# One hybrid decoder layer: the order of the first block's weight splits, one transposed norm row, two value transposes and two square-root tables

## The chip, the cores and the metric

The kernel runs on the 8 cores of one Trainium2 chip, in one launch. Each core has TensorE (PE, the matmul engine, with its weight loads shown as PEld), VectorE (DVE), ScalarE (ACT), GpSimd (POOL) and SyncE (SP), which issues most DMAs; ACT issues some as well. The metric is the device time in microseconds (us) of the slowest core; the time of a kernel is the median over its runs. Durations and starts come from one execution that the hardware profiler recorded on the slowest core (core 7).

## The reference

One layer over 2048 tokens of width 1024, cut to what matters here:

```python
h = rms_norm(x, norm_mix_g)
z = h @ w_in
zs = token_shift(z[..., :RWKV_COLS], mu_shift)        # z + (prev - z) * mu
r, k, v, xw, xa, xg = split(zs)
w = -softplus(-(w0 + tanh(xw) @ w_up)) - 0.5          # "low-rank" products with w_up, a_up
decay = exp(-exp(w));  a = sigmoid(a0 + xa @ a_up);  g = sigmoid(xg) @ g_up
kk = normalised(k * k_k);  k = k * (1 + (a - 1) * k_a)
y = rwkv7_scan(r, decay, k, v, kk, a)                 # state update, token by token, 8 heads
y = group_norm(y) * lnx_g + lnx_b                     # over each head: mean, variance, square root
y = (y + sum(r * k * r_k) * v) * g
att = swa_sink_attention(zq, zk, zv, sinks, rel_bias) # window of 128 keys
x = x + concat(y, att) @ w_out
x = x + square(relu(rms_norm(x, norm_mlp_g) @ w_ff_up)) @ w_ff_down
x = x + rms_norm(p @ ple_proj) * sigmoid(x @ ple_gate)
return rms_norm(x, final_norm_g)
```

## The kernel before

Each core owns 256 tokens, but the scan's state has to come from all tokens ahead of them, so each core walks over 8 blocks of 256 tokens (`pre_block(b)`, b from 0 to 7; the eighth is its own) and then does the rest for its own block alone: the other input features (`rest`), attention and the output of the scan (`mixing`), the output projection, the MLP and the gated embedding (`fin`), and the last norm.

A block makes nine chunks z0 to z8 of 128 features: z0 feeds the low-rank products, z1 to z4 are keys, z5 to z8 values. Everything is done in pairs of a high and a low part: the high part is a rounded copy made by ACT, the low part the difference, and a chunk is 24 multiplications of 128 x 256 (8 slices of the width, each high by high, high by low and low by high). For the tokens this pair is `h_hi`, `h_lo` (`norm_high` on ACT, line 706; `norm_low` on GpSimd, line 1132), for the weights `w_hi`, `w_lo`. The weights are split once, in block 0: `high(i)` on ACT (line 691), `low(i)` on DVE (line 900), for i from 0 to 8.

The list `PRE_STEPS` is PE's order: `z0` ... `z8` in six pieces each, with the low-rank products `lora0` to `lora3` behind z1 to z4 (line 514) and `inv` and `norm` behind z5. Tables (`BLOCK_ACT`, `BLOCK_DVE`, `BLOCK_POOL`) say at which piece each of the other engines takes its steps; a step waits by semaphore for what it needs. A chunk goes from PSUM through `mu` on ACT (line 751) and `zs` on DVE (line 969), and chunk i may start on PE when `zs` of chunk i-2 is done. `lora0` needs the tanh of z0 split into `lz_hi` (ACT, line 772) and `lz_lo` (DVE, line 983); its sigmoids are `sw` and `av` on ACT (lines 778, 785). The squares `kk_sq` (lines 793, 794) feed the 64 small multiplications of `norm` (line 525), whose result DVE turns into `q`. The scan of the decay is `cum` (line 989), its exponentials are on ACT (lines 805, 809), and from them DVE makes `alpha` (line 1008), `kp` (line 1012) and `beta` (line 1016).

`inv_row` (line 458) prepares the next block's token norm: GpSimd takes the reciprocal root of the mean squares of two columns in Newton steps (lines 1148 to 1154), PE turns the result into a row in PSUM, and DVE scales the transposed tokens `xt` with it (`norm_scale`, line 917).

From block 1 on, `weave` puts the tail of block b-1 among the steps of block b: products of the block (line 546 is its first), then a chain of five levels in which DVE adds PE's product (`prep`, line 1068), masks it (1032) and transposes it (1034) for PE's next level (line 580); behind the levels come `inv` (1079) and `q` (660). The last tail runs among the `rest` and `mixing` steps. `MIX` is a table of steps with a place between 0 and 1, sorted by place, which sets the order there for all engines: `vt0` and `vt1` are the transposes of the attention's values on DVE (line 2047; they wait for a DMA that brings `v_raw` back from DRAM), `lg` the logits (2022 and on), `dn`, `pt` the later steps of the softmax, `yq`, `yv`, `yr` the squares, their sums and the square root of the output norm (1837, 2101, 1840).

`own_loads` (line 1971) issues four small loads from ACT: the sinks, a padding column, and the two rows `lnx`. ACT needs another function table whenever the function is not in the one that is loaded (the rows `ACT_TABLE_LOAD`).

## Time and profile before

| what | value |
|---|---|
| median of 3 runs | 864.38 us (863.9 to 898.34) |
| the profiled execution's own time | 863.36 us |
| its span on the slowest core | 861.2 us (cores 851.4 to 861.2) |
| PE busy | 770.3 us, 89% |
| PEld busy | 690.3 us, 80% |
| DVE busy | 492.1 us, 57% |
| ACT busy | 428.3 us, 50% |
| POOL busy | 105.7 us, 12% |
| chain that ended last | PE 70%, DVE 14%, ACT 6%, issue 5%, DMA 2% |

Busy times say which engine works most; they do not say what a wait at one place is worth. For that, one reads the timeline of the place: each row has its start, its length and, in brackets, the idle time ahead of it on that engine and what ended it.

### The profile page before, as it was taken

To read this page: it belongs to the slowest core of one execution; us is meant where nothing else is said; L and a number is where in the kernel's file an instruction comes from. 1 tells how busy PE (TensorE), PEld (TensorE's weight loads), DVE (VectorE), ACT (ScalarE), POOL (GpSimd) and SP (SyncE) were. 2 spreads that over 40 slices of the span, in tenths; PEclk is the share of its full clock that TensorE was granted. 3 is DMA by queue.
4 is the path that set the end of the run, shared out by engine and by line. 5 is a ranking of instruction groups with operands and counts; after the bars stand their busy time and mean duration, and the time that the engine had idled before them with its cause. 6 is when DMAs were issued, how large, how long until landed. Compare 5 with 4: busy or idle time off the path is not lost.

```text
span 861.2 us, 34432 instructions; the slowest of 8 cores (851.4 to 861.2 us)
## 1 busy us (share of the span) xinstructions
PE 770.3 (89%) x15876; PEld 690.3 (80%) x15876; DVE 492.1 (57%) x815; ACT 428.3 (50%) x793; POOL 105.7 (12%) x215
## 2 busy tenths in 40 slices
PE   2788999998998998998998896897689999999995
PEld 2678898887887987987887896786579898989874
DVE  5475465456355466555656645824756565656665
ACT  3783473463563652753734721433556354545465
POOL 0041140140140140131220200112000000000000
PEclk9989999999999999999999998898999999999998
DMA  8721030030030030120022124014345756565751
GB/s 214 191 70 50 4 97 9 4 100 4 4 100 5 4 100 5 28 77 4 3 76 78 56 63 97 3 34 130 119 126 171 209 167 208 173 201 171 223 164 74
DMA packets 49564, 77.88 MB, mean 90 GB/s; under 512 B 4331, under 2 KB 35980, under 8 KB 49420
## 3 DMA queue, kind: packets, MB, share of 16 engines
q1 hardware_dynamic: 47376, 74.84, 29.5%
q8 instruction: 125, 2.05, 1.0%
q10 hardware_dynamic: 2044, 0.84, 0.5%
q14 instruction: 19, 0.16, 0.1%
HBM read 74.41 MB, written 1.64 MB: 88 GB/s over the span
## 4 chain that ended last, share of the span: by engine, by line
PE 70%; DVE 14%; ACT 6%; issue 5%; DMA 2%; SPq 1%; ACTq 0%; POOL 0%; DVEq 0%
PE pre_ps L495 7%; PE pre_ps L580 6%; PE pre_ps L1664 5%; PE pre_ps L496 5%; PE pre_ps L497 5%; PE pre_ps L1667 5%; PE pre_ps L1668 5%; PE pre_ps L1696 4%; PE pre_ps L1699 4%; PE pre_ps L1700 4%; PE pre_ps L642 2%; DVE pre_up L1032 2%; DVE pre_ax L1034 2%; DVE pre_xs L1068 2%; PE pre_ps L553 2%
## 5 line engine op out<-in xcount | busy, mean ns | idle before, releaser
L495 PE MATMUL pre_ps<-pre_h_hi,pre_w_hi 128*128 128x256 f32 x576 | 181.5, 315 | 6.3 <-DVE pre_h_lo L947 3.7
L497 PE MATMUL pre_ps<-pre_h_hi,pre_w_lo 128*128 128x256 f32 x576 | 164.8, 286 | 1.3 <-issue 1.3
L496 PE MATMUL pre_ps<-pre_h_lo,pre_w_hi 128*128 128x256 f32 x576 | 165.0, 287 | 0.8 <-issue 0.8
L495 PEld LDWEIGHTS pre_ps<-pre_h_hi,pre_w_hi 128*128 128x128 f32 x576 | 111.6, 194 | 15.7 <-DVE pre_w_lo L900 4.7
L496 PEld LDWEIGHTS pre_ps<-pre_h_lo,pre_w_hi 128*128 128x128 f32 x576 | 112.3, 195 | 2.3 <-issue 2.3
L497 PEld LDWEIGHTS pre_ps<-pre_h_hi,pre_w_lo 128*128 128x128 f32 x576 | 112.1, 195 | 0.9 <-issue 0.9
L1994 DVE TENSOR_TENSOR w_first<-raw,w_first 128x1024 fp32r<-128x1024 f32 x55 | 67.0, 1221 | 30.2 <-ACT w_first L1783 30.2
L1783 ACT ACTIVATE w_first<-raw 128x1024 fp32r<-128x1024 f32 x55 | 57.9, 1054 | 41.6 <-PE pre_ps L1664 38.5
L580 PE MATMUL pre_ps<-pre_xs,pre_ax 32*32 32x32 f32 x5120 | 57.9, 197 | 22.2 <-DVE pre_ax L1034 14.0
L580 PEld LDWEIGHTS pre_ps<-pre_xs,pre_ax 32*32 32x32 f32 x5120 | 51.1, 108 | 31.7 <-DVE pre_ax L1034 19.6
L751 ACT ACTIVATE pre_shifted<-pre_ps,par 128x256 f32<-128x256 f32 x72 | 33.9, 471 | 69.8 <-PE pre_ps L497 66.2
L1132 POOL TENSOR_TENSOR pre_h_lo<-pre_xt,pre_h_hi 128x256 fp32r<-128x256 f32 x56 | 39.9, 735 | 112.4 <-ACT pre_h_hi L706 112.4
L1068 DVE TENSOR_TENSOR pre_xs<-pre_ps,pre_xs 128x512 f32<-128x512 f32 x32 | 22.1, 690 | 47.4 <-PE pre_ps L580 47.4
L1696 PE MATMUL pre_ps<-act_hi,w_first 128*128 128x256 f32 x168 | 47.6, 283 | 0.0
L1700 PE MATMUL pre_ps<-act_hi,w_first 128*128 128x256 f32 x168 | 47.5, 283 | 0.0
L1699 PE MATMUL pre_ps<-act_lo,w_first 128*128 128x256 f32 x168 | 47.5, 283 | 0.0
L969 DVE SCALAR_TENSOR_TENSOR pre_kz<-pre_ps,pre_omu,pre_shifted 128x256 f32<-128x256 f32 x32 | 14.9, 464 | 56.5 <-ACT pre_shifted L751 56.5
L1664 PE MATMUL pre_ps<-w_first,h_hi 128*128 128x512 f32 x108 | 43.0, 398 | 0.0
L1994 DVE TENSOR_TENSOR w_third<-raw,w_third 128x1024 fp32r<-128x1024 f32 x27 | 33.0, 1221 | 16.9 <-ACT w_third L1783 16.9
L1667 PE MATMUL pre_ps<-w_first,h_hi 128*128 128x512 f32 x108 | 42.5, 394 | 0.0
L1668 PE MATMUL pre_ps<-w_first,h_lo 128*128 128x512 f32 x108 | 42.4, 393 | 0.0
L830 ACT ACTIVATE pre_raw<-pre_ps 128x512 f32<-128x512 f32 x48 | 26.8, 593 | 29.8 <-PE pre_ps L596 29.0
(307 smaller groups left out, 1819.5 us busy)
## 6 DMA issues: line engine op xcount, KB each, us to landing
raw<-in_w_ff_up SPq DMA_DIRECT2D x32, 512.0 KB, 4.1
raw<-in_w_ff_down SPq DMA_DIRECT2D x32, 512.0 KB, 4.0
pre_xt<-in_x_t SPq DMA_DIRECT2D x32, 256.0 KB, 3.2
pre_xt<-in_w_in SPq DMA_DIRECT2D x11, 512.0 KB, 4.6
raw<-in_w_out SPq DMA_DIRECT2D x8, 512.0 KB, 4.9
raw<-in_w_gate SPq DMA_DIRECT2D x8, 512.0 KB, 3.6
pre_kkr<-in_x SPq DMA_DIRECT2D x6, 512.0 KB, 3.8
pre_cum<-in_x SPq DMA_DIRECT2D x6, 512.0 KB, 5.0
```

What stands on the lines that cost most here:

```text
L495: T.matmul(dst, wh, hi[:, k, :], start=(k == 0), stop=False)
L496: T.matmul(dst, wh, lo[:, k, :], start=False, stop=False)
L497: mm = T.matmul(dst, wl, hi[:, k, :], start=False, stop=(k == DK - 1))
L580: mm = T.matmul(ps[sub32(i), Z, h * SUB:(h + 1) * SUB], ax[sub32(i), h, :], xs[sub32(i), h, :], start=True, stop=True)
L1664: mm = T.matmul(dst, ah, wh, start=(first and k == 0), stop=False)
L1667: T.matmul(dst, ah, wl, start=False, stop=False)
L1668: mm = T.matmul(dst, al, wh, start=False, stop=(final and k == 1))
L1696: mm = T.matmul(ps[:, bank, 0:OWN], wh, act_hi[:, k, :], start=(k == 0), stop=False)
L1699: T.matmul(ps[:, bank, 0:OWN], wh, act_lo[:, k, :], start=False, stop=False)
L1700: mm = T.matmul(ps[:, bank, 0:OWN], wl, act_hi[:, k, :], start=False, stop=(k == DK - 1))
L1783: S.activation(w_split[n % 3][0], raw[:, n % 4, :], ACT.Copy).then_inc(w_hi_done, 1)
L1994: V.tensor_tensor(w_split[n % 3][1], raw[:, n % 4, :], w_split[n % 3][0].bitcast(F32), ALU.subtract).then_inc(w_lo_done, 1)
```

## The change

1. In block 0, the weight split `high(3)` on ACT comes one piece later, behind `lz_hi`; `low(2)` on DVE comes behind `zs0`, `low(3)` behind `lz_lo`.
2. `low(0)` and `low(8)` are made by GpSimd instead of DVE.
3. In block 0 alone, `inv_row(1)` moves on PE from behind z5 into z7, behind its fourth piece (18 of its 24 multiplications), and waits for DVE's `q` in place of ACT's `av3`.
4. `own_loads` moves on ACT from block 0 to block 2, ahead of `mu2`.
5. In `MIX`, `vt0` and `vt1` move from 0.266 and 0.270 to 0.298 and 0.345, so behind DVE's first logits (`lg00`, `lg10`).
6. Two square roots of a constant column are added on ACT, whose results nobody reads: ahead of `yq0`, and behind the last sigmoid of the last stage. Each brings the table of the square root in at that place. The tile `eps` becomes 4 columns wide for them.

```diff
-                    if job == "inv" and b + 1 < ALL_BLOCKS:
-                        pe.wait_ge(*pre_act.done(b, "av3"))
+                    if (job, r) == (("inv", 0) if b else ("z7", 3)) and b + 1 < ALL_BLOCKS:
+                        pe.wait_ge(*(pre_act.done(b, "av3") if b else pre_dve.done(b, "q")))
                         inv_row(b + 1)
...
-                Prefix.own_loads(act)
...
+                    if b == 2 and (job, r) == ("z3", 0):
+                        Prefix.own_loads(act)
-                    if b == 0 and job[0] == "z" and r == 2 and 2 <= int(job[1:]) + 2 < len(PRE_F):
+                    if b == 0 and job[0] == "z" and r == (3 if job == "z1" else 2) and 2 <= int(job[1:]) + 2 < len(PRE_F):
                         high(int(job[1:]) + 2)
...
-                    if r == 1:
-                        low(0)
...
+                dve.wait_ge(w_lo_done, 1)
                 low(1)
...
-                    if b == 0 and job[0] == "z" and r == 3 and 2 <= int(job[1:]) + 2 < len(PRE_F):
+                    if b == 0 and (job, r) == ("z1", 2):
+                        low(2)
+                    if b == 0 and job[0] == "z" and r == (4 if job == "z1" else 3) and 3 <= int(job[1:]) + 2 < len(PRE_F) - 1:
                         low(int(job[1:]) + 2)
...
+            def low(i):
+                pool.wait_ge(w_hi_done, i + 1)
+                G.tensor_tensor(w_lo[:, i, :], place_of[i], w_hi[:, i, :].bitcast(F32), ALU.subtract).then_inc(w_lo_done, 1)
+
             def first():
+                low(0)
                 pool.wait_ge(con_in, 16)
                 yield
...
+                    if b == 0 and s == at_piece(6, 3):
+                        pool.wait_ge(w_lo_done, len(PRE_F) - 1)
+                        low(len(PRE_F) - 1)
...
-MIX = [(0.100, "loads"), (0.150, "store_v"), (0.266, "vt0"), (0.270, "vt1"), (0.275, "sc00"), (0.285, "lg00"), (0.300, "ex00"), (0.310, "sc10"),
+MIX = [(0.100, "loads"), (0.150, "store_v"), (0.298, "vt0"), (0.345, "vt1"), (0.275, "sc00"), (0.285, "lg00"), (0.300, "ex00"), (0.310, "sc10"),
...
                         if kind == "yq":
+                            if t == 0:
+                                S.activation(pre.warm[:, 0:1], eps[:, :], ACT.Sqrt)
...
+                            if n:
+                                S.activation(pre.warm[:, 1:2], eps[:, :], ACT.Sqrt)
```

What the change does to the order is shown at three places. The first is PE in block 0, as two pieces of the difference of the two orders (what an instruction waits for stands in brackets). The first is the end of z5 (lines 496, 497), with the norm row (line 458) and the 64 multiplications of `norm` (line 525).

```order
 L496 MATMUL pre_ps<-pre_h_lo,pre_w_hi 128x256
 L497 MATMUL pre_ps<-pre_h_hi,pre_w_lo 128x256
-L458 MATMUL pre_ps<-con,pre_stat 128x128 [waits pre_sum_pool,pre_block_act]
-L458 MATMUL pre_ps<-con,pre_stat 128x128
 L525 MATMUL pre_ps<-pre_heads,pre_be 64x2 [waits pre_block_act]
 L525 MATMUL pre_ps<-pre_heads,pre_be 64x2 x31
```

The norm sums now follow z5 directly. The piece of the same difference from z7 on PE:

```order
 L496 MATMUL pre_ps<-pre_h_lo,pre_w_hi 128x256
 L497 MATMUL pre_ps<-pre_h_hi,pre_w_lo 128x256
+L458 MATMUL pre_ps<-con,pre_stat 128x128 [waits pre_sum_pool,pre_block_dve]
+L458 MATMUL pre_ps<-con,pre_stat 128x128
 L495 MATMUL pre_ps<-pre_h_hi,pre_w_hi 128x256
 L496 MATMUL pre_ps<-pre_h_lo,pre_w_hi 128x256
```

The row has left its place ahead of the norm sums and of all of z6, and stands in z7, where it waits for DVE.

The second place is ACT in block 0 from `mu0` on. `pre_at` is the buffer of weight chunk 3, the first line 767 (768 after) is the tanh. Before:

```order
L751 ACTIVATE pre_shifted<-pre_ps,par 128x256
L767 ACT_TABLE_LOAD
L767 ACTIVATE pre_kkr<-pre_kkr 64x256
L691 ACTIVATE pre_w_hi<-pre_at 128x1024
L772 ACTIVATE pre_lz_hi<-pre_kkr 128x256
L751 ACTIVATE pre_shifted<-pre_ps,par 128x256
```

And in the changed kernel:

```order
L750 ACTIVATE pre_shifted<-pre_ps,par 128x256
L768 ACT_TABLE_LOAD
L768 ACTIVATE pre_kkr<-pre_kkr 64x256
L773 ACTIVATE pre_lz_hi<-pre_kkr 128x256
L691 ACTIVATE pre_w_hi<-pre_at 128x1024
L750 ACTIVATE pre_shifted<-pre_ps,par 128x256
```

`lz_hi` and the split of chunk 3 have changed places.

The third place is DVE in the stage behind the last block, where the value transposes (`v_win`) stood ahead of the level chain. Before:

```order
L1034 STREAM_TRANSPOSE pre_ax<-pre_up 128x512
L1102 TENSOR_TENSOR pre_w_lo<-pre_xt,pre_w_hi 128x1024
L2047 STREAM_TRANSPOSE v_win<-v_raw 128x640 x2
L1068 TENSOR_TENSOR pre_xs<-pre_ps,pre_xs 128x512
L1032 TENSOR_TENSOR pre_up<-pre_xs,con 128x512
L1034 STREAM_TRANSPOSE pre_ax<-pre_up 128x512
L2022 SCALAR_TENSOR_TENSOR logit<-pre_ps,bias 128x320 x2
```

And where the first of them stands in the changed kernel:

```order
L2046 TENSOR_REDUCE small<-logit 128x4
L2050 TENSOR_TENSOR small<-small,pre_own_sink 128x4
L2052 TENSOR_SCALAR small<-small 128x4
L2053 TENSOR_TENSOR small<-pre_own_sink,small 128x4
L2061 STREAM_TRANSPOSE v_win<-v_raw 128x640
L1070 TENSOR_TENSOR pre_xs<-pre_ps,pre_xs 128x512
L1034 TENSOR_TENSOR pre_up<-pre_xs,con 128x512
L1036 STREAM_TRANSPOSE pre_ax<-pre_up 128x512
```

The first transpose now follows the small steps of the first logits, and a level of the chain follows it; the second stands behind the next logits in the same way.

## Rows read from the trace of the kernel before

**Rows 1.** Windows: us, busy us (instructions) by engine, granted clock, DMA share, GB/s.
```profile
30.44:47.60 17.16, 16.13 (x116) 14.45 (x114) 6.51 (x9) 13.63 (x28) 2.16 (x7) 0.90 0.52 122
51.90:58.60 6.70, 6.70 (x77) 6.68 (x74) 5.30 (x10) 4.81 (x10) 1.07 (x2) 0.50 0.27 81
58.70:64.30 5.60, 5.60 (x48) 5.55 (x47) 3.94 (x8) 4.34 (x10) 3.98 (x7) 1.00 0.61 165
...
553.70:560.30 6.60, 6.60 (x115) 5.59 (x103) 4.26 (x14) 3.03 (x11) 1.25 (x1) 0.50 0.01 2
```

**Rows 2.** Timeline of PE, block 0: start, us, engine, line, tiles, idle time before.
```profile
29.78 0.39 PE L514 MATMUL pre_ps<-pre_lz_hi,pre_lora_hi 64*128 64x256 f32 x2 [3.56 <-issue]
...
51.21 0.41 PE L458 MATMUL pre_ps<-con,pre_stat 128*128 128x128 f32 x2 [3.51 <-ACT pre_sw L805]
51.55 1.67 PE L525 MATMUL pre_ps<-pre_heads,pre_be 64*64 64x2 f32 x64
...
64.39 0.69 PE L546 MATMUL pre_ps<-con,pre_al 64*64 64x64 f32 x32
```

**Rows 3.** Timelines of PE and DVE around 530 us, sorted by start.
```profile
527.29 0.53 PE L580 MATMUL pre_ps<-pre_xs,pre_ax 32*32 32x32 f32 x38 [0.20 <-issue]
...
532.15 0.84 DVE L2047 STREAM_TRANSPOSE v_win<-v_raw 128x640 f32<-128x640 f32 x1 [2.48 <-DMA v_raw<-zT]
532.92 0.65 DVE L1068 TENSOR_TENSOR pre_xs<-pre_ps,pre_xs 128x512 f32<-128x512 f32 x1
...
535.10 1.93 PE L580 MATMUL pre_ps<-pre_xs,pre_ax 32*32 32x32 f32 x128 [4.41 <-DVE pre_ax L1034]
```

**Rows 4.** Timelines of ACT and DVE at the output norm.
```profile
605.78 1.28 ACT L1840 ACT_TABLE_LOAD   x1
605.80 0.69 DVE L2101 TENSOR_REDUCE pre_own_sums<-rb 128x8 f32<-128x512 f32 x1 [0.69 <-ACT rb L1837]
607.08 0.30 ACT L1840 ACTIVATE pre_own_sums<-pre_own_sums,pre_own_eps 128x8 f32<-128x8 f32 x1
```

**Rows 5.** Timeline of ACT, block 0.
```profile
23.88 1.06 ACT L691 ACTIVATE pre_w_hi<-pre_bt 128x1024 fp32r<-128x1024 f32 x1 [0.71 <-DVE omka L952]
...
30.44 0.47 ACT L778 ACTIVATE pre_sw<-pre_ps,par 128x256 f32<-128x256 f32 x1 [0.38 <-PE pre_ps L514]
...
34.78 1.60 ACTq L1971 DMA_DIRECT2D pre_own_sink<-in_sinks  x1
...
37.94 0.48 ACT L751 ACTIVATE pre_shifted<-pre_ps,par 128x256 f32<-128x256 f32 x1 [3.52 <-issue]
...
50.15 1.04 ACT L805 ACTIVATE pre_sw<-pre_cum 128x1024 f32<-128x1024 f32 x1
```

**Rows 6.** Timeline of POOL, the last Newton step for block 1.
```profile
50.87 0.19 POOL L1154 TENSOR_TENSOR pre_stat<-pre_stat 128x2 f32<-128x2 f32 x1
```

**Rows 7.** Timeline of DVE, end of block 0.
```profile
53.71 1.16 DVE L1008 SCALAR_TENSOR_TENSOR pre_al<-pre_kkr,pre_sw 128x1024 f32<-128x1024 f32 x1
...
55.92 0.87 DVE L917 SCALAR_TENSOR_TENSOR pre_xt<-pre_xt,par,pre_ps 128x256 f32<-128x256 f32 x2
...
60.51 0.47 DVE L969 SCALAR_TENSOR_TENSOR pre_vz<-pre_ps,pre_omu,pre_shifted 128x256 f32<-128x256 f32 x1
```

**Rows 8.** Groups of instructions on POOL by shape: busy us, mean ns, idle before.
```profile
L2256 POOL TENSOR_TENSOR logit<-logit,small 128x640 f32<-128x640 f32 x4 | 5.0, 1253 | 58.1 <-DVE small L2055 58.1
```

**Rows 9.** Timeline of all engines, 66 to 67 us.
```profile
66.17 1.33 POOL L1132 TENSOR_TENSOR pre_h_lo<-pre_xt,pre_h_hi 128x256 fp32r<-128x256 f32 x2
66.17 0.66 DVE L1019 COPY pre_shifted<-pre_shifted 128x9 f32<-128x9 f32 x1
```

**Rows 10.** Timeline of ACT at the last norm.
```profile
853.15 1.28 ACT L1979 ACT_TABLE_LOAD   x1
```

**Rows 11.** Timelines of ACT and DVE in block 2, chunk z2.
```profile
147.62 0.47 ACT L751 ACTIVATE pre_shifted<-pre_ps,par 128x256 f32<-128x256 f32 x1 [0.87 <-PE pre_ps L497]
...
150.66 0.69 DVE L1068 TENSOR_TENSOR pre_xs<-pre_ps,pre_xs 128x512 f32<-128x512 f32 x1 [1.06 <-PE pre_ps L580]
```

More of the change, by code:

```diff
@@ L294, in prefix_state @@
         stat = sb("stat", [P, 3, ALL_TILES])
-        eps_warm = sb("eps", [P, 2])
+        eps_warm = sb("eps", [P, 4])
         eps, warm = eps_warm[:, 0:1], eps_warm[:, 1:2]
@@ L1200, in prefix_state @@
         (Prefix.ps, Prefix.kz, Prefix.vz, Prefix.av, Prefix.kkr, Prefix.sw, Prefix.cum, Prefix.al, Prefix.be, Prefix.ka, Prefix.q,
-         Prefix.at, Prefix.vt, Prefix.akm, Prefix.x64, Prefix.w_hi, Prefix.w_lo, Prefix.h_mem, Prefix.shifted, Prefix.omu, Prefix.eps) = (
-             ps, kz, vz, av, kkr, sw, cum, al, be, ka, q, at, vt, akm, x64, w_hi, w_lo, h_mem, shifted, omu, eps)
+         Prefix.at, Prefix.vt, Prefix.akm, Prefix.x64, Prefix.w_hi, Prefix.w_lo, Prefix.h_mem, Prefix.shifted, Prefix.omu, Prefix.eps, Prefix.warm) = (
+             ps, kz, vz, av, kkr, sw, cum, al, be, ka, q, at, vt, akm, x64, w_hi, w_lo, h_mem, shifted, omu, eps, eps_warm[:, 2:4])
         Prefix.pe, Prefix.act, Prefix.dve, Prefix.pool = pre_pe, pre_act, pre_dve, pre_pool
```

## The prediction, made before the change was run

> **What bounds the kernel now.** I read the page's busy times first: TensorE (PE) is busy 770.3 of 861.2 us, 89% of the span, and the chain that ended last is 70% PE. Work that leaves another engine is therefore worth nothing by itself; only the stretches where PE waits can pay. So next I looked in PE's timeline for idle time at the places that the diff touches, then at the granted clock there, since PE runs behind a gap at a granted 0.50 (1.2 GHz) for some microseconds: at 0.50 a stretch of 6.70 us held 77 PE records, where 5.60 us at 1.00 (2.4 GHz) held 48 large multiplications, 0.117 us each [rows 1]. The waits lie in the first block (3.56 and 3.51 us [rows 2]), around 530 us, where the level chain's DVE work is late (4.41 us [rows 3]), and at the output norm near 605 us, where a square root is late [rows 4].
>
> In the first block ACT is the engine that sets the pace: between 30.44 us and the end of z5's last square at 47.60 it is busy all the time [rows 1] but for the 3.52 us in which it issues DMAs [rows 5]. PE then stops at the end of z5 and takes the norm row of the next block first, at 51.21 us [rows 2]. That row waits for the root that GpSimd makes in short steps, of which the last ended at 50.87 + 0.19 = 51.06 [rows 6]. So the row, and not the norm sums behind it, holds PE there, and z6 starts only behind both, at half clock.
>
> **Part 1, ACT in the first block.** The four loads of `own_loads` take ACT from 34.78 to 37.94 us: 3.16 us removed from a list without gaps. The step `lz_hi` now stands ahead of a weight split (about 1.04 us, as the activation of the same size at 50.15), so `lora0` can leave about 2 us earlier than 29.78 [rows 2]; but ACT itself, with the same work ahead of `sw0`, can use only the 0.38 us that it idled at 30.44. The wait of 0.71 us at 23.88, for DVE, shrinks as low(0) is no longer DVE's: between 0 and 0.71, as the weights must have landed too; I take 0.35. Together 3.16 + 0.38 + 0.35 = 3.9 us: z5's squares and PE's end of z5 come at 43.8 instead of 47.7 us (51.21 less 3.51). PE could become the later of the two, since it is busy 16.13 of the 17.16 us itself, at a mean clock of 0.90 [rows 1]: from a `lora0` 2.1 us earlier, and with the 1.0 us that it idles in that window closed, its list ends at 47.7 - 3.1 = 44.6 at that clock, and 1.6 earlier (10% of 16.1) if the clock stays full behind a gap of 1.5 instead of 3.56 us. I take 43.8, with 0.8 more as the bound.
>
> **Part 2, the norm row on PE.** Behind z5 the norm sums take 1.67 us [rows 2], to 45.45; z6 takes 24 x 0.117 = 2.8, to 48.25, if the clock is still full; 18 of z7's take 2.1, and the row 0.41: done at 50.8 us. This is later in PE's order but not in time: before, it was done at 51.6. A new wait appears on DVE: its next step in order is the first scaling of the next block's tokens, which needs that row, and behind it are queued the rest of the scaling, kp, beta and zs6. Before, that scaling began at 55.92 and zs6 at 60.51 [rows 7]. DVE's alpha, 1.16 us [rows 7], follows ACT's exponential of 50.15, which now ends at 50.15 + 1.04 - 3.9 = 47.3 [rows 5]; without low(8) behind alpha, DVE is at the scaling by 48.5 and starts it at 50.85, 5.07 us earlier; zs6 follows at 55.4. z8 must wait for zs6, which frees its PSUM, so it begins at about 56.0. PE has finished z7 at 51.6, so it idles 4.4 us. Behind idle times of 3.56 and 4.41 us PE fell to 0.50, so I put z8 at 2.8 us and half of the extra 2.8 on top (bounds 0 and 2.8): it ends at 60.15, where before the next block's work began at 64.39 [rows 2]. **The first block gains 4.2 us, between 2.0 and 5.6.**
>
> **Part 3, two low parts on GpSimd.** No 128x1024 subtraction on GpSimd is in the trace. From 128x640 at 1253 ns [rows 8] it would be 2.0 us, from two of 128x256 at 1.33 [rows 9] 2.7 us. low(0) is hidden behind the token splits of the start; low(8) begins at about 49.4, two activations of 1.04 behind that exponential, ends by 52.1, and is needed at 56. By themselves both cost nothing. Their side effect: beside such a GpSimd subtraction, a DVE copy of nine columns took 0.66 us [rows 9], so DVE may be held while both run, at most from 50.85 to 52.1, 1.25 us of the scaling and kp; I put nothing in the sum.
>
> **Part 4, the value transposes.** DVE waits for two loads of `v_raw`, 2.48 us for the second [rows 3]. Queued behind it is the level chain, with its step L1068 at 532.92 [rows 3]. PE's product for it is done at 527.29 + 0.53 = 527.8, so with the transposes gone it starts 5.1 us earlier. The transposes themselves (0.84 us each) come back later between logit work, ahead of further chain steps, so 5.1 - 1.7 = 3.4 us remain at the chain's end. PE's idle time of 4.41 us shrinks with it. Two stretches at half clock stood there; that from 553.70 is 6.6 us long [rows 1], about 3.3 us more than at full clock. With an idle time gone one may go too: I add 0.6, with bounds of -0.9 and 3.3. **4.0 us, between 2.5 and 6.7.**
>
> **Part 5, root tables.** In the mixing stage the table is loaded at 605.78 (1.28 us), DVE's sum is ready at 605.80 + 0.69 = 606.49, and the root starts at 607.08 [rows 4]: loaded early, the root starts **0.55** sooner (0.6 less an issue). The Trainium skill, "ScalarE: Activation LUTs", section "What ACT_TABLE_LOAD costs", adds to a load of 1283 ns a drain of about 1380 ns; by that page the gain here would be 1.9 us and the time 854.4. The trace agrees with the load's 1.28, but has the root 0.02 us behind it and no gap ahead of it, so it bears out no drain. At the end the load stands at 853.15 directly behind a square on a list without a gap [rows 10]; it only changes places there: 0, within 0.15.
>
> **Part 6, own_loads in block 2.** ACT idles 0.87 us ahead of the step at 147.62 where they now stand [rows 11]. With 3.16 us of issuing that step comes at 149.9 and DVE's step behind it at about 150.85, where the level chain wants DVE at 150.66 [rows 11]: **-0.2 us** (0 to -0.6).
>
> **The rivals.**
> - *The clock holds.* If PE's gaps no longer cost a half-clock stretch: 5.6 in the first block, 6.7 in the rest stage, 0.55 and -0.2: 12.65 us off, 851.7. For it: fewer gaps. Against: the 4.4 us gap of part 2 is new.
> - *z6 and z7 run at half clock.* If PE falls to 0.50 behind z5, where it fell before, 42 multiplications take 42 x 0.117 = 4.9 us more ahead of the norm row, and all of DVE's later steps move by it: the first block gains next to nothing (0.7 with a z8 that follows more closely), 859.3. For it: the window from 51.90 did just that. Against: it followed a gap of 3.51 us which is now under 1.
> - *GpSimd and DVE meet* in low(8), the scaling and kp: 1.25 us lost, 857.1. For it: the stretched copy [rows 9]. Against: low(8) is more than half done when the scaling starts. The Trainium skill, "SBUF — State Buffer", section "Who interferes with whom", speaks against this move too: VectorE and GpSimd share a pair of ports that the first to issue holds for its whole instruction, and VectorE comes into it with `tensor_tensor` only where both inputs lie in SBUF. By that rule kp alone, due at 51.6, would wait until 52.1, and the time would be 856.3; the stretched copy agrees that one can hold the other.
> - *Nothing in the rest stage*: the logits' chain, which the transposes now delay by 1.7 us, becomes what PE waits for: 859.8.
> - *Slower.* The issues in block 2 hold up ACT longer than in block 0. Once the four take over 3.0 us, each further microsecond moves the level chain by one, and from 3.0 + 8.75 = 11.75 us on the change is a loss; at 13 us the time would be 865.6. For it: the first of the four took 1.60 us, three times the others [rows 5], so an issue can stretch. Against: in block 0 all four together took no more than the 3.16.
> - *It does not do as it says*: `lora0` is already late for another reason and ACT waits elsewhere; then parts 1 and 2 fall to under 1 us, near 860.
>
> **How the numbers follow.** 4.2 + 4.0 + 0.55 + 0 - 0.2 = 8.55 us off the profiled run's own 863.36, so 854.8; the median of the three runs, 864.38, is 1.0 above it, so **855.8 us**, with its own range of 852.5 to 859.5 (the sum of all the lower bounds, 2.0 + 2.5 + 0.55 - 0.15 - 0.6 = 4.3, gives 860.1, but they hardly come together). Chances: forecast 0.50; the clock holds 0.13; half clock in z6 and z7 0.13; the meeting of GpSimd and DVE 0.08; nothing in the rest stage 0.11; slower, or not as it says, 0.05. The range from 851 to 861.5 takes in the case in which the clock holds, with 0.7 to spare, and nearly all of the case with nothing in the rest stage (at the first block's lower bound 2.0 + 0.55 - 0.2 are off, 862.0); it leaves out the slower case and what lies outside the bounds. 2% of this kernel is 17.3 us, about what a measurement of it can tell from no change. No case but an unforeseen one goes beyond that on either side: 0.02, 0.96, 0.02.
>
> **What would show it.** Right: z5 ends near 43.8 us and the norm sums follow without a wait; the norm row is done near 50.8 inside z7, and PE waits about 4.4 us ahead of z8, for zs6; block 1's first work is at about 60; DVE shows no wait for `v_raw`, and L1068's third round of the last block starts 9 us earlier on the profile's clock (4.0 from the front, 5.1 here); the output norm's root follows DVE's sum at once. Wrong: a granted 0.50 in z6; a low(8) over 3 us; PE's idle time ahead of 535 us unchanged; a gap ahead of the level chain in block 2.

## The result and the profile after

| | before | changed |
|---|---|---|
| median of 4 runs | 864.14 us (860.89 to 898.34) | 855.43 us (853.93 to 856.35) |
| ratio, 95% interval | 1 | 0.9921 [0.9898, 0.9944] |

The ratio leaves out the run of 898.34 us, 4% above the fastest of before, as a slow one. The change gains 0.8%: within 2%, but the interval is clear of 1. It makes 6.8 us (4.8 to 8.8) of 864.1. The predicted 855.8 us lies 0.4 from the median measured; that is closer than the steps behind it, of which some were mis-sized.

The page of the changed kernel (core 1, own time 853.93 us): the span and the busy times of the engines.

```profile
span 851.8 us, 34436 instructions; the slowest of 8 cores (846.1 to 851.8 us)
...
PE 769.7 (90%) x15876; PEld 690.7 (81%) x15876; DVE 491.8 (58%) x813; ACT 428.6 (50%) x795; POOL 111.6 (13%) x217
```

PE works as long as before; the span is shorter because PE waits less. POOL has 5.9 us more, 4.75 of it in the two low parts (2.36 and 2.39).

PE's timeline in block 0, the rows that answer to [rows 2].

```profile
27.48 0.39 PE L514 MATMUL pre_ps<-pre_lz_hi,pre_lora_hi 64*128 64x256 f32 x2 [1.99 <-issue]
...
44.16 1.11 PE L525 MATMUL pre_ps<-pre_heads,pre_be 64*64 64x2 f32 x64
...
50.33 0.38 PE L458 MATMUL pre_ps<-con,pre_stat 128*128 128x128 f32 x2
...
56.15 0.39 PE L495 MATMUL pre_ps<-pre_h_hi,pre_w_hi 128*128 128x256 f32 x1 [4.74 <-DVE pre_vz L969]
...
60.71 0.69 PE L546 MATMUL pre_ps<-con,pre_al 64*64 64x64 f32 x32
```

The norm sums stand at 44.16 us with no idle time ahead of them, 7.4 earlier than in [rows 2], the norm row later in z7. But z8 (line 495) waits 4.74 us for `zs6`, so at block 1's first products (line 546) 3.7 us are left between these two cores, and 2.6 on the mean of the eight (63.09 to 60.51).

DVE's timeline at the end of block 0, against [rows 7], and after it POOL's `low(8)`.

```profile
47.43 1.23 DVE L1010 SCALAR_TENSOR_TENSOR pre_al<-pre_kkr,pre_sw 128x1024 f32<-128x1024 f32 x1 [0.44 <-ACT pre_sw L806]
...
50.83 0.87 DVE L918 SCALAR_TENSOR_TENSOR pre_xt<-pre_xt,par,pre_ps 128x256 f32<-128x256 f32 x2 [2.17 <-PE pre_ps L458]
51.62 1.43 DVE L1014 TENSOR_TENSOR pre_kz<-pre_kz,pre_cum 128x1024 f32<-128x1024 f32 x1
...
55.62 0.47 DVE L969 SCALAR_TENSOR_TENSOR pre_vz<-pre_ps,pre_omu,pre_shifted 128x256 f32<-128x256 f32 x1
```

```profile
49.58 2.39 POOL L1160 TENSOR_TENSOR pre_w_lo<-pre_raw,pre_w_hi 128x1024 fp32r<-128x1024 f32 x1 [2.58 <-ACT pre_w_hi L691]
```

The new wait is there: DVE stands 2.17 us until PE has the row (line 458). `low(8)` ends at 51.97, ahead of its use.

PE's windows (length, busy time and records of PE, PEld, DVE, ACT, POOL, granted clock, DMA share, GB/s): the stretch up to the norm sums, z6 and z7, and z8.

```profile
28.70:43.80 15.10, 15.10 (x113) 14.22 (x113) 7.33 (x11) 14.63 (x29) 2.31 (x8) 0.89 0.56 164
44.16:50.70 6.54, 6.54 (x111) 6.52 (x111) 4.02 (x7) 6.21 (x10) 3.63 (x6) 1.00 0.10 31
56.10:60.60 4.50, 4.45 (x24) 4.42 (x24) 1.65 (x4) 3.70 (x7) 3.76 (x6) 0.62 0.54 145
```

z6 and z7 run at 1.00, on all eight cores, where [rows 1] have 0.50; behind the gap of 4.74 us z8 runs at 0.62 (0.50 to 0.64 over the cores). In the first window PE is busy all the time: it paces block 0 as much as ACT does.

DVE's timeline in the rest stage, against [rows 3]: the chain's steps (line 1070) and the two transposes (line 2061).

```profile
525.60 0.69 DVE L1070 TENSOR_TENSOR pre_xs<-pre_ps,pre_xs 128x512 f32<-128x512 f32 x1 [1.35 <-PE pre_ps L580]
...
531.37 0.84 DVE L2061 STREAM_TRANSPOSE v_win<-v_raw 128x640 f32<-128x640 f32 x1
532.13 0.65 DVE L1070 TENSOR_TENSOR pre_xs<-pre_ps,pre_xs 128x512 f32<-128x512 f32 x1
...
537.28 0.84 DVE L2061 STREAM_TRANSPOSE v_win<-v_raw 128x640 f32<-128x640 f32 x1
```

Neither transpose waits for `v_raw`, but each now stands directly ahead of chain work. The third round, at 532.13 here, is on a core that came late; on the mean of the cores it starts 8.4 us earlier than before (523.0 against 531.4), where the forecast had 9. On the mean PE's idle time ahead of its products behind that round is gone (3.4 us before). Of the two stretches of 6.8 us at half clock one is left here, from 541.2; PE's windows around it:

```profile
533.00:540.00 7.00, 5.17 (x158) 4.63 (x156) 6.79 (x15) 4.84 (x19) 1.25 (x1) 1.00 0.02 5
540.00:545.00 5.00, 3.65 (x78) 3.35 (x86) 3.53 (x6) 0.60 (x1) 1.25 (x1) 0.62 0.00 0
```

ACT and DVE at the output norm, against [rows 4], by start.

```profile
593.73 1.28 ACT L1847 ACT_TABLE_LOAD   x1
...
597.42 0.69 DVE L2115 TENSOR_REDUCE pre_own_sums<-rb 128x8 f32<-128x512 f32 x1 [0.69 <-ACT rb L1849]
...
598.14 0.30 ACT L1852 ACTIVATE pre_own_sums<-pre_own_sums,pre_own_eps 128x8 f32<-128x8 f32 x1 [0.75 <-DVE pre_own_sums L2115]
```

The root starts 0.03 us behind DVE's sum (597.42 + 0.69 = 598.11), where before it was 0.59 behind (607.08 less 606.49): 0.56 saved, and as much on the mean of the cores.

ACT in block 2, the first and the last of the four loads and the step behind them, against [rows 11].

```profile
140.56 0.35 ACTq L1985 DMA_DIRECT2D pre_own_sink<-in_sinks  x1
...
141.91 0.53 ACTq L1985 DMA_DIRECT2D pre_own_ln<-in_lnx_b  x1
142.54 0.47 ACT L750 ACTIVATE pre_shifted<-pre_ps,par 128x256 f32<-128x256 f32 x1 [1.08 <-PE pre_ps L497]
```

The four take 1.9 us here (140.56 to 142.44), and the step behind them waited for PE at the end. On other cores they take up to 3.9 us (mean 2.6), and on cores 2 and 4 the step behind them waits for nothing else that the profile shows.

### The profile page after: what moved, and what is told of

Same layout as the page of the kernel before. It is cut to its first block, busy times and chain, and to the rows that moved or that the text cites. A ratio compares the mean times of both kernels' runs of the same rounds, so it can differ in the third digit from the quotient of the medians.

```text
span 851.8 us, 34436 instructions; the slowest of 8 cores (846.1 to 851.8 us)
## 1 busy us (share of the span) xinstructions
PE 769.7 (90%) x15876; PEld 690.7 (81%) x15876; DVE 491.8 (58%) x813; ACT 428.6 (50%) x795; POOL 111.6 (13%) x217
## 4 chain that ended last, share of the span: by engine, by line
PE 76%; DVE 13%; issue 5%; ACT 4%; DMA 1%; SPq 0%; ACTq 0%; DVEq 0%
PE pre_ps L495 8%; PE pre_ps L496 6%; PE pre_ps L497 6%; PE pre_ps L580 6%; PE pre_ps L1674 5%; PE pre_ps L1677 5%; PE pre_ps L1678 5%; PE pre_ps L1709 4%; PE pre_ps L1706 4%; PE pre_ps L1710 4%; PE pre_ps L642 2%; DVE pre_up L1034 2%; DVE pre_xs L1070 2%; PE pre_ps L553 2%; DVE pre_ax L1036 2%
## 5 line engine op out<-in xcount | busy, mean ns | idle before, releaser
L580 PE MATMUL pre_ps<-pre_xs,pre_ax 32*32 32x32 f32 x5120 | 55.5, 194 | 18.6 <-DVE pre_ax L1036 9.3
L580 PEld LDWEIGHTS pre_ps<-pre_xs,pre_ax 32*32 32x32 f32 x5120 | 49.3, 105 | 27.3 <-DVE pre_ax L1036 14.6
```

What stands on the lines that cost most here:

```text
L580: mm = T.matmul(ps[sub32(i), Z, h * SUB:(h + 1) * SUB], ax[sub32(i), h, :], xs[sub32(i), h, :], start=True, stop=True)
```

## The experiments

Ratios resolve some 0.3 to 0.4%, about 3 us, while the parts are worth 0.2 to 4. So the parts are read from places in the traces: each number below is the mean over the eight cores of one profiled execution, from starts in each core's timeline. "Sums" is the start of the norm sums, "block 1" and "block 2" that of the first products of the tail woven into that block (line 546). "Chain" is the time from DVE's first chain step in the rest stage to the transpose behind the chain (line 1081), "root" from the same step to the root of the output norm.

The mean span of the eight cores, over the runs behind the ratio and against before on the same chip, varies less than the slowest core's time. By it changed_again is 6.6 us faster than before (5.0 to 8.1), vt_alone 3.0 (1.5 to 4.5) and first_alone 2.5 (1.2 to 3.7).

| kernel | ratio [95%] | sums | block 1 | block 2 | chain | root |
|---|---|---|---|---|---|---|
| before | 1 | 50.67 | 63.09 | 124.08 | 27.31 | 86.03 |
| changed | 0.9921 [0.9898, 0.9944] | 43.64 | 60.51 | 119.79 | 25.45 | 83.15 |
| changed_again | 0.9911 [0.9878, 0.9943] | 43.48 | 60.66 | 120.39 | 25.12 | 82.31 |
| vt_alone | 0.9975 [0.9936, 1.0014] | 51.13 | 63.77 | 124.85 | 25.18 | 83.36 |
| first_alone | 0.9983 [0.9953, 1.0012] | 44.36 | 61.10 | 120.57 | 27.66 | 84.98 |
| row_alone | 0.9968 [0.9925, 1.0011] | 46.99 | 63.69 | 123.83 | 27.59 | 85.54 |
| row_at_z6_end | 0.9900 [0.9872, 0.9929] | 44.00 | 59.53 | 119.69 | 25.90 | 82.84 |
| row_back | 0.9918 [0.9885, 0.9950] | 47.00 | 60.10 | 120.96 | 25.04 | 82.02 |
| own_loads_back | 0.9961 [0.9930, 0.9992] | 45.92 | 62.87 | 122.81 | 24.60 | 81.96 |
| split_order_back | 0.9941 [0.9898, 0.9985] | 46.17 | 62.76 | 123.59 | 24.84 | 81.88 |
| lows_back | 0.9925 [0.9898, 0.9953] | 43.84 | 60.78 | 120.61 | 24.79 | 81.36 |
| vt_later | 0.9932 [0.9903, 0.9960] | 43.84 | 60.96 | 120.94 | 24.47 | 82.96 |
| zs6_early | 0.9938 [0.9904, 0.9971] | 43.81 | 57.12 | 122.29 | 24.76 | 81.76 |
| zs6_early_low_on_dve | 0.9936 [0.9905, 0.9966] | 43.20 | 55.57 | 119.40 | 25.39 | 82.62 |

How far such a mean moves by chance is seen in kernels with the same block 0: at block 2 before and vt_alone differ by 0.8, and changed, changed_again and vt_later by up to 1.2. Their means, 124.5 and 120.4, are what the parts are held against there.

**The value transposes alone** (before, with two numbers of `MIX` changed).

```diff
-(0.266, "vt0"), (0.270, "vt1")
+(0.298, "vt0"), (0.345, "vt1")
```

> The kernel before with only the two value transposes moved later. My theory (part 4 of the prediction): DVE no longer waits for the loads of v_raw, the level chain's third round starts about 5 us earlier and 3.4 us of that remain at the chain's end: about 4.0 us faster than before, a ratio of 0.995. Rival, from the two traces: averaged over the cores, the lead of the changed kernel grew by only 1.9 us between the first round of the last level chain and its end, since the logit work and the transposes now stand ahead of the later rounds: about 2 us faster, 0.998. Second rival: nothing, 1.000, if PE has other work there.

The chain is 2.1 us shorter than in before, the root 2.7 earlier. By the ratio alone the part can't be told from no change.

**The first block alone** (changed, with the transposes back and without the early table loads).

```diff
-(0.298, "vt0"), (0.345, "vt1")
+(0.266, "vt0"), (0.270, "vt1")
...
-S.activation(pre.warm[:, 0:1], eps[:, :], ACT.Sqrt)
...
-S.activation(pre.warm[:, 1:2], eps[:, :], ACT.Sqrt)
```

> The changed kernel with the value transposes back at their old places and without the two added square roots: only the first block's changes and own_loads in block 2. My theory: 4.0 us faster than before (4.2 in the first block less 0.2 in block 2), 0.9954; the lead over before at the start of block 2's tail is what remains at the end. Rival, from the two traces: the lead was 4.3 us there on the mean of the cores and 5.5 us from block 4 on, so something else gains about 1 us in blocks 2 to 4: 5.3 us faster, 0.9939. If that extra lead is chance, this run's trace shows it elsewhere or not at all.

At block 2 it leads the old mean by 3.9 us, and the chain is as long as before: the two halves are apart. The ratio, 0.9983, is less than that lead (0.45%), which would be 0.9955 and lies just inside its interval; by the mean spans the gain is 2.5 us, and 3.7 at most. So it is not shown that the whole lead reaches the end.

**The norm row alone** (before, with the changed kernel's condition).

```diff
-if job == "inv" and b + 1 < ALL_BLOCKS:
-    pe.wait_ge(*pre_act.done(b, "av3"))
+if (job, r) == (("inv", 0) if b else ("z7", 3)) and b + 1 < ALL_BLOCKS:
+    pe.wait_ge(*(pre_act.done(b, "av3") if b else pre_dve.done(b, "q")))
```

> The kernel before with only the norm row moved into z7 on PE. My theory: without the earlier ACT list z5 ends at 47.7 us as before; the norm sums end at 49.4, z6 at 52.2, 18 of z7's at 54.3, so the row is done at 54.7, 3 us later than before, while DVE, with low(8) in its list, reaches the scaling at about 54.5: it starts 1 us earlier than at 55.92, and the time is 0 to 1 us less, 0.999 to 1.000. Rival: the row's wait on PE was itself the cost, and removing that idle time of 3.5 us alone gives the first block's gain: 3.5 us faster, 0.996.

The sums come 3.7 us earlier than in before, but block 2 only 0.6 earlier than the old mean. What PE no longer waits for ahead of the sums it waits for later, ahead of z8 (4.54 us on the mean).

**The row back** (changed, with that condition undone).

```diff
-if (job, r) == (("inv", 0) if b else ("z7", 3)) and b + 1 < ALL_BLOCKS:
-    pe.wait_ge(*(pre_act.done(b, "av3") if b else pre_dve.done(b, "q")))
+if job == "inv" and b + 1 < ALL_BLOCKS:
+    pe.wait_ge(*pre_act.done(b, "av3"))
```

> The changed kernel with the norm row back ahead of the norm sums on PE. My theory, from the trace of the changed kernel: GpSimd's root is ready at 47.0 us, z5 ends at 43.8; PE idles 3.2 us, the row is done at 47.5 and the norm sums at 48.7, q and alpha follow on DVE until 50.4, where the scaling starts: 0.4 us earlier than in the changed kernel. z6 starts 3.5 us later and at half clock, z7 ends near 57, later than zs6, so z8 follows z7 without a gap and at full clock: the start of block 1's work moves by less than 1.5 us, 0.993 to 0.994 against before. Rival: the row's place is what gives the first block its gain, and putting it back costs 3.5 us: 0.996.

PE's timeline in block 0 of row_back (core 0).

```profile
46.02 0.66 PE L458 MATMUL pre_ps<-con,pre_stat 128*128 128x128 f32 x2 [3.50 <-ACT pre_sw L806]
46.61 1.89 PE L525 MATMUL pre_ps<-pre_heads,pre_be 64*64 64x2 f32 x64
...
56.66 0.39 PE L495 MATMUL pre_ps<-pre_h_hi,pre_w_hi 128*128 128x256 f32 x1 [0.32 <-DVE pre_vz L969]
```

The 3.50 us ahead of the row are back, and the gap ahead of z8 is 0.32 instead of 4.74. On the mean of the cores z8 starts 1.4 us later than in the changed kernels (57.03 against 55.67) but runs at a clock of 1.00 instead of 0.6, so block 1 comes 0.5 earlier; block 2 comes 0.6 later. The rival, by which the wait was worth its 3.5 us, fell.

**The loads back** (changed, with `own_loads` in block 0).

```diff
-if b == 2 and (job, r) == ("z3", 0):
     Prefix.own_loads(act)
```

> The changed kernel with own_loads back in block 0 on ACT. My theory: ACT's list is the pace of block 0, so the 3.16 us come back one for one there: z5 ends at 46.9, everything behind it is 3.2 us later, and block 2 is 0.2 us shorter: 3.0 us slower than the changed kernel, 0.9955 against before. Rival: PE's own list, busy 15.1 of 15.1 us between 28.7 and 43.8 in the changed kernel, is as long as ACT's, so without own_loads it was PE that set the end of z5, and less than 2 us come back: 0.994.

PE at `lora3` in own_loads_back (core 7), and its window up to z5's end.

```profile
37.59 0.39 PE L514 MATMUL pre_ps<-pre_lz_hi,pre_lora_hi 64*128 64x256 f32 x2 [2.56 <-ACT pre_av L785]
```

```profile
28.70:46.00 17.30, 14.56 (x176) 13.47 (x176) 7.81 (x11) 14.79 (x31) 3.03 (x8) 1.00 0.31 85
```

Now PE waits for ACT on this core, 2.7 us of this window, with its clock at 1.00 throughout. On the mean it idles 1.8 us between `lora0` and the sums, against 0.3 in the changed kernels; on cores 2 and 3, which spend 6.8 us of that stretch at half clock, it doesn't idle at all. The sums come 2.4 us later than in the changed kernels, block 2 likewise, between what the two theories gave.

**The splits' old order** (changed, with `high` and `low` at the pieces of before).

```diff
-if b == 0 and job[0] == "z" and r == (3 if job == "z1" else 2) and 2 <= int(job[1:]) + 2 < len(PRE_F):
+if b == 0 and job[0] == "z" and r == 2 and 2 <= int(job[1:]) + 2 < len(PRE_F):
     high(int(job[1:]) + 2)
...
-if b == 0 and (job, r) == ("z1", 2):
-    low(2)
-if b == 0 and job[0] == "z" and r == (4 if job == "z1" else 3) and 3 <= int(job[1:]) + 2 < len(PRE_F) - 1:
+if b == 0 and job[0] == "z" and r == 3 and 2 <= int(job[1:]) + 2 < len(PRE_F) - 1:
     low(int(job[1:]) + 2)
```

> The changed kernel with the order of the weight splits as before: high(3) ahead of lz_hi on ACT, low(2) ahead of zs0 and low(3) ahead of lz_lo on DVE. On the mean of the cores the first block's changes brought the start of block 2's tail from 124.5 us (two traces with the old front) to 120.4 (three with the new one), 4.1 us; undone one by one, own_loads cost 2.4 of it, the norm row 0.6 and the two low parts 0.2. My theory: the rest, 0.9 us, is the order of the splits, since PE's list is as long as ACT's once own_loads are gone, so that PE's later lora0 (by 1.0 us for high(3) and about 1.2 for the low parts) holds up the end of z5: 0.9 us more, 121.3. Rival: ACT alone sets the end of z5, and only the 0.4 us that it idles ahead of sw0 come back: 120.8.

PE's timeline in block 0 of split_order_back (core 7), and the window of the changed kernel's first line above.

```profile
28.65 0.58 PE L514 MATMUL pre_ps<-pre_lz_hi,pre_lora_hi 64*128 64x256 f32 x2 [3.56 <-issue]
...
46.15 1.11 PE L525 MATMUL pre_ps<-pre_heads,pre_be 64*64 64x2 f32 x64
```

```profile
28.70:43.80 15.10, 15.10 (x104) 12.80 (x105) 5.62 (x9) 12.23 (x26) 0.82 (x5) 0.83 0.48 141
```

Here ACT has time to spare (12.23 busy of 15.10, against 14.63) and PE none, at a clock of 0.83; between `lora0` and the sums PE idles on none of the eight cores. The sums come 2.6 us later, block 2 3.2. The size expected, 0.9, was too small. On the mean of the cores `lora0` starts 1.75 us later than in the changed kernels (28.66 against 26.91), behind a gap of 3.3 us instead of 1.7, and PE then spends 5.3 us at half clock instead of 2.6, which by an estimate costs it half of the difference, 1.4 us more. The two together are about what comes back.

**Both low parts back on DVE** (changed).

```diff
+if r == 1:
+    low(0)
...
-3 <= int(job[1:]) + 2 < len(PRE_F) - 1:
+3 <= int(job[1:]) + 2 < len(PRE_F):
     low(int(job[1:]) + 2)
...
-dve.wait_ge(w_lo_done, 1)
...
-low(0)
...
-pool.wait_ge(w_lo_done, len(PRE_F) - 1)
-low(len(PRE_F) - 1)
```

> The changed kernel with low(0) and low(8) back on DVE. My theory: low(8), 1.2 us on DVE, falls into the 2.17 us that DVE waits there for the norm row, and kp, held up by 0.2 us beside GpSimd's low(8), gets that back; low(0) costs ACT's high(2) at most 0.5 us, where the landing of the weights held it anyway in part. Together 0 to 0.5 us slower than the changed kernel: block 2's tail starts within 0.5 us of the changed kernel's, 120.1 us on the mean of the cores in its two traces. Rival: each of the two takes its 1.2 us on the path, 1.2 to 2.4 us slower, 0.994 against before.

0.2 us at the sums, block 1 and block 2: this part of the change is worth nothing that can be measured.

**The transposes later still** (changed).

```diff
-(0.298, "vt0"), (0.345, "vt1")
+(0.385, "vt0"), (0.400, "vt1")
```

> The changed kernel with the value transposes still later, at 0.385 and 0.400 in the table, so behind the end of the last level chain, where DVE idles 1.37 and 1.16 us. My theory: what the transposes cost in the changed kernel is the 0.84 us each by which they hold up the last rounds of the chain; here they fall into DVE's idle time: the chain's end comes 1.7 us earlier after its first round (25.4 us from the first round to the transpose in the changed kernel, 27.3 before, so 23.7 here), and the time is 1 to 1.7 us less than the changed kernel's. Rival: behind the chain the logits' steps are what PE waits for, so that what is gained at the chain's end is lost again until the output norm, and the time is the same.

DVE's timeline behind the chain in vt_later (core 2), and PE's at the logits' next product (line 1543).

```profile
546.01 0.71 DVE L1081 STREAM_TRANSPOSE pre_up<-pre_xs 128x512 f32<-128x512 f32 x1
...
548.19 0.83 DVE L2061 STREAM_TRANSPOSE v_win<-v_raw 128x640 f32<-128x640 f32 x1
```

```profile
553.64 1.32 PE L1543 MATMUL pre_ps<-pre_kkr,pre_kz 64*32 64x160 f32 x32 [2.76 <-DVE logit L2043]
```

Both transposes stand behind the chain, which is 0.8 us shorter, and the root comes no earlier (82.96). On the mean of the cores PE's wait behind the chain (line 660) shrinks to 1.0 us, from 3.0 and 2.4 in the changed kernel's two traces, but its wait for DVE's logits grows to 2.8, from 0.7 and 1.0. So the rival held: a shorter chain is worth nothing further here.

**The changed kernel again**, unaltered, for a second trace.

> The changed kernel itself once more, so that the three kernels beside it have it on their own chip. By its four runs the ratio is 0.992 (0.9898 to 0.9944). My theory: the lead comes from the first block (3.5 to 4.3 us at the start of block 2's tail) and from the transposes (2 to 3 us), 0.55 us from the root: 0.9925. If the lead of about 1 us that grew in blocks 2 to 4 in its first trace was chance, this trace has none there.

The places repeat within 0.6 us up to block 2.

**The norm row at the end of z6** (changed).

```diff
-("z7", 3)
+("z6", 5)
```

> The changed kernel with the norm row one step earlier, at the end of z6 instead of inside z7. In the changed kernel DVE stands idle for 2.17 us ahead of the scaling, waiting for the row, and PE then 4.74 us ahead of z8, waiting for zs6. My theory: the row is then done at about 48.5 us instead of 50.7, the scaling starts right behind alpha at 48.7, zs6 and z8 come 2.1 us earlier: 2.1 us faster than the changed kernel, 0.9896 against before. Rival: GpSimd's low(8), which then runs beside kp, or ACT's high and ascale steps take the place of the row: zs6 comes less than 1 us earlier, and the time is that of the changed kernel, 0.992.

POOL's and DVE's timelines at the end of block 0 of row_at_z6_end (core 4).

```profile
51.74 3.32 POOL L1160 TENSOR_TENSOR pre_w_lo<-pre_raw,pre_w_hi 128x1024 fp32r<-128x1024 f32 x1 [2.85 <-ACT pre_w_hi L691]
```

```profile
51.62 1.22 DVE L1014 TENSOR_TENSOR pre_kz<-pre_kz,pre_cum 128x1024 f32<-128x1024 f32 x1
...
53.53 2.62 DVE L1018 TENSOR_TENSOR pre_be<-pre_kz,pre_be 128x1024 f32<-128x1024 f32 x1
```

The first scaling starts 1.75 us earlier than in the changed kernel (48.56 against 50.31, means), `zs6` only 0.8 (54.35 against 55.18): `low(8)` and DVE's two-input steps now run side by side, and both stretch (3.32 for 2.39, 2.62 for 1.56). Block 1 gains 1.0, block 2 0.7; the time can't be told from the changed kernel's.

**`zs6` ahead of `kp`** (the kernel above; in block 0 alone `mu6` and `zs6` come earlier on ACT and DVE, and GpSimd's `kappa` behind its last low part; the diff is cut to the two shifts).

```diff
+FIRST_ACT, FIRST_DVE = earlier(PRE_ACT, "mu6", "ak"), earlier(PRE_DVE, "zs6", "kp")
...
+if b == 0 and (job, r) == ("z6", 2):
+    shift(6)
...
+if step == "scale0" and b == 0:
+    shift(6)
```

> The changed kernel with, in block 0 alone, the norm row at the end of z6, chunk 6's steps mu6 and zs6 ahead of the scaling, kp and beta instead of behind them, and GpSimd's kappa behind its last low part. My theory: z8 waits only for low(8) and starts near 52.3 us instead of 55.5, without a long gap of PE and so at full clock; block 1's first work then waits for the last scaling, near 56 instead of 60.5, and z0 for the last low part of the tokens: 3 to 4 us faster than the changed kernel, 0.988 against before. Rival: GpSimd's low parts and DVE's kp and beta hold each other up, as in the kernel with the row at z6's end, where beta took 2.62 instead of 1.56 us and low(8) 3.3 instead of 2.39: then the tokens' low parts are what block 1 waits for, and the gain is 1 us, 0.991.

`zs6` comes at 48.61 (mean) instead of 55.18 and block 1 3.4 us earlier, but block 2 1.9 later. On core 7 `kp` takes 3.34 us beside `low(8)`, and PE stops in the middle of block 1's products. The rows are DVE's, POOL's and PE's in turn:

```profile
50.70 3.34 DVE L1031 TENSOR_TENSOR pre_kz<-pre_kz,pre_cum 128x1024 f32<-128x1024 f32 x1
```

```profile
50.57 2.38 POOL L1177 TENSOR_TENSOR pre_w_lo<-pre_raw,pre_w_hi 128x1024 fp32r<-128x1024 f32 x1 [3.22 <-ACT pre_w_hi L704]
```

```profile
61.93 1.12 PE L566 MATMUL pre_ps<-con,pre_vz 128*128 128x128 f32 x4 [2.61 <-DVE pre_vz L984]
```

**The same with `low(8)` on DVE** and ACT's two norm sums behind `mu8`.

```diff
-if step[:3] == "sum":
+if step[:3] == "sum" and b:
     norm_sum(2 * b + 4 + int(step[3:]))
+if step == "mu8" and b == 0:
+    norm_sum(4)
+    norm_sum(5)
...
+if step == "scale1" and b == 0:
+    low(len(PRE_F) - 1)
...
-pool.wait_ge(w_lo_done, len(PRE_F) - 1)
-low(len(PRE_F) - 1)
```

> The kernel with zs6 early, with two things added in block 0: low(8) back on DVE, between the first scaling and kp, and ACT's two sums of squares for block 2 behind mu8. In the trace of the kernel with zs6 early, kp took 3.34 us instead of 1.22 beside GpSimd's low(8), and ACT's sums stood 2.3 us ahead of mu8, for which PE then waited 2.61 us in the middle of block 1's first products, with z0 at half clock behind it. My theory: kp takes 1.2 us again, block 1's first products start near 57 us on that core and are not interrupted; z0 ends some 3 us earlier than there; block 2's tail starts near 117 us on the mean of the cores, against 120.1 in the changed kernel and 122.3 with zs6 early: 3 us faster than the changed kernel. Rival: the low parts of the tokens on GpSimd are the last thing that z0 waits for, and they, beside DVE's operations with two inputs, end no earlier than 60 us: 1 us or less faster than the changed kernel.

DVE's `kp` on core 4 and PE on core 0.

```profile
50.83 1.22 DVE L1036 TENSOR_TENSOR pre_kz<-pre_kz,pre_cum 128x1024 f32<-128x1024 f32 x1
```

```profile
65.43 0.58 PE L509 MATMUL pre_ps<-pre_h_lo,pre_w_hi 128*128 128x256 f32 x1 [2.52 <-issue]
```

```profile
66.00:72.00 6.00, 6.00 (x142) 5.23 (x140) 1.18 (x2) 2.50 (x5) 0.00 (x0) 0.50 0.03 10
```

`kp` is back at 1.22. Block 1 leads by 5.0 us, block 2 by 1.0. In four of the eight cores PE stops for 2.5 to 3.5 us in z0 and goes on at 0.50. It is not the tokens' low parts, which the rival named: on every core GpSimd has ended them by 58.5. What PE waits for there the profile does not show; it stays open. No version is measurably faster than the changed kernel.

## Why the prediction was right or wrong

1. **The first block (4.2 forecast)** holds as a sum, but not where it was put. With the old block 0, block 2 comes at 124.5 us (before, vt_alone), with the new one at 120.4 (changed, changed_again, vt_later): 4.1 us. The single steps of the slowest core stand close to the forecast: sums 44.16 for 43.8, the row done at 50.71 for 50.8, scaling 50.83 for 50.85, `zs6` 55.62 for 55.4, the gap ahead of z8 4.74 for 4.4, block 1 at 60.71 for 60.15. But the forecast counted the gain from core 7 of before, which came 1.3 us later to block 1 than the mean. On the mean of the cores only 2.7 us are there at block 1 (63.4 to 60.7): z8 starts 4.6 us earlier (forecast 5.4) and loses 1.9 at half clock (forecast 1.4). The other 1.4 come inside block 1, where no term had them. About 0.7 of it is a wait of PE for `zs8`: on the mean 0.7 us in before and 0.8 in vt_alone, and gone in the three traces of the new one (the row below is core 7 of before). That the sum came out is in part luck.

```profile
66.20 0.66 PE L553 MATMUL pre_ps<-con,pre_vz 128*128 128x128 f32 x4 [0.53 <-DVE pre_vz L969]
```

2. **The step that failed inside it** is "ACT itself, with the same work ahead of `sw0`, can use only the 0.38 us". That priced the earlier `lora0` by ACT alone and left PE's list as a bound of 0.8. Taken back singly, the loads cost 2.4 us and the order 3.2: with the row (0.6) and the low parts (0.2) more than the 4.1 of all together. ACT's and PE's lists in block 0 are about equally long and run side by side; without the loads ACT's gets shorter, with an earlier `lora0` PE's, both by its start and by less time at half clock behind a shorter gap, and what comes out is the smaller of the two. Of 3.9 us the order carries a full share, not a tenth. The 3.16 us for the loads were also too much: that is the longest of the eight cores in before, whose mean is 2.2.
3. **The norm row** is worth 0.6 to 0.7 us, not the 3.51 of its idle time. Forecast so, and seen both ways (row_alone, row_back), though each of these is no more than such a mean moves by chance: the wait moves to z8, and the half clock with it.
4. **The low parts** cost nothing by themselves (2.36 and 2.39 us, within 2.0 to 2.7), as forecast; `kp` took 1.43 instead of 1.22 beside `low(8)`, 0.2 of the 1.25 that were feared.
5. **The value transposes (4.0 forecast) were worth 2.5.** The old place gives a mean of 85.5 us from the first chain step to the root (before, first_alone, row_alone), the new one 82.2 (nine kernels, vt_later aside), 3.3 with the root's 0.55, so 2.75; the transposes alone (83.36) give 2.2. What was mis-sized is the 5.1 us for the stall. It was read from core 7, the slowest of that run, and is the longest of the eight: from PE's product to the chain's step they run from 1.8 to 5.1 us, with a mean of 4.1, and of 4.0 in first_alone and row_alone. Less the 1.7 for the transposes themselves this leaves 2.4, and the chain's end came 2.4 earlier; nothing is seen on top of it of the 0.6 added for the clock. What is late next is the logits' work, as vt_later shows; the rival with nothing at all here fell.
6. **The root (0.55 forecast)**: 0.56. The Trainium skill, "ScalarE: Activation LUTs", section "What ACT_TABLE_LOAD costs", adds a drain of about 1380 ns to a load of 1283; the gain here shows the load's remainder alone, without a drain, and the measurement decides.
7. **The loads in block 2 (0.2 forecast)** cost about 0.4, if anything: the products of block 3 start 61.2 us behind those of block 2 in four traces without the loads there (60.9 to 61.4), 61.6 in ten with them (60.9 to 62.4). The ranges overlap, so the size is not shown.
8. **The other rivals.** The clock did not hold everywhere (0.62 in z8 and behind 540 us), nor did it fall in z6 and z7 (1.00). The issues in block 2 took 1.9 to 3.9 us over the cores, in part more than the 3.0 that the slower case asked for, but far from its 11.75. The first wait of ACT in part 1, of which 0.35 was to go, did not shrink: it is about 1.2 us on the mean both before and after, though its step starts 0.8 earlier.

The places add up to 4.1 + 2.5 + 0.55 - 0.4 = 6.75 us, by the ratio 6.8 (4.8 to 8.8), and 7.7 (4.9 to 10.5) beside changed_again. The forecast sum of 8.55 is at the upper side of these; that the median came out as forecast owes something to the spread of medians.

## What to carry to other kernels

Where two engines run equally long lists side by side, taking work from one is worth only as much as the other also loses, so price such edits together, as the smaller of two lists, and not as a sum of terms. A stall read from the slowest core is likely one of the longest, as were the 5.1 us for the transposes (mean 4.1) and the 3.16 for the loads (mean 2.2): read the same place on all cores before it becomes a term. A wait ahead of an engine's next step is worth the difference to what is late next, here 0.6 us of 3.5.

## What the runs showed of the hardware

- GpSimd's subtraction and DVE's two-input steps hold each other up: with `low(8)` running, `kp` took 3.34 us instead of 1.22 (zs6_early) and `beta` 2.62 instead of 1.56, and `low(8)` itself 3.32 instead of 2.39 (row_at_z6_end). Each time the one that started second did most of its work behind the first: `kp` ends 1.09 us behind `low(8)` (54.04, 52.95), `beta` likewise (56.15, 55.06), and `low(8)` 2.22 behind `kp` (55.06, 52.84). The Trainium skill, "SBUF — State Buffer", section "Who interferes with whom", has it so: a VectorE instruction with both inputs in SBUF contends with one of GpSimd that reads SBUF, and the loser is blocked. The traces agree. In the changed kernel the two overlap by 0.35 us only (`kp` from 51.62, `low(8)` until 51.97).
- The same four issues on ACT took 1.9 us at best and up to 3.9, in either place: 1.9 to 3.1 over the cores of before in block 0 (mean 2.2), 1.9 to 3.9 in block 2 of the changed kernel (mean 2.6). Single issues run from 0.35 to 2.54 us. The 1.60 of [rows 5] was on one core.
- A lead shrinks on its way: the 3.4 us that zs6_early has at block 1 are -1.9 at block 2, the 5.0 of zs6_early_low_on_dve are 1.0.
